# Two merge panels go from single FP32 products to three split ones, four remainders go to GpSimd, and the last panel is cut by columns

## The chip, the cores and the metric

The kernel runs on the 8 cores of one Trainium2 chip. Every core computes 128 of the 1024 tokens, without exchange between cores. The metric is the device time in microseconds of the slowest core. All rows of the trace are from one profiled execution, on its slowest core.

## What is computed

One decoder layer and a final norm: sparse attention with three branches (compressed, selected, window) and a pooling mixer, merged by sigmoid gates, then an output projection and a squared-ReLU MLP. Cut to what matters here:

```python
h = rmsnorm(x, norm1_g)
proj = h @ w_in                        # q, keys and values, gates, u_pool, merge
merge = sigmoid(proj[..., o_merge:]).reshape(B, S, 2, 1024)
a = nsa_attention(q, ..., gates) @ w_attn_proj
b = pool_mixer(u_pool, w_pool, pool_scale) @ w_pool_proj
x = x + (merge[..., 0, :] * a + merge[..., 1, :] * b) @ w_out
h = rmsnorm(x, norm2_g)
x = x + square(relu(h @ w_ff1)) @ w_ff2
return rmsnorm(x, final_g)
```

All data are float32. The merge columns of `w_in` are 2048 wide: four panels of 512 columns.

## The kernel before

**Panels and quarters.** The weights come as panels of 1024 rows x 512 columns (or the same size the other way), each in four quarters (n, j) of 512 KB, 128 x 1024 in SBUF, which is two steps of 128 rows each. Panel numbers: PU (pooling input), PM to PM+3 (the four merge panels), PAB and PAB+1 (the mixers' projections, pooling and attention), PO and PO+1 (output projection), and from PF on 16 panels of the MLP, up and down alternating. SyncE loads the quarters in the order of the list `ORDER` into five raw slots, `w_raw`; a slot's quarter is loaded again once the products of the panel five before are done (semaphore `pan_mm`).

**Split products.** A weight quarter is split in two parts of the fast type FP32R: ScalarE casts it (`split_hi`, L543, tile `w_hi`), VectorE subtracts (`split_lo`, L378, `w_lo`, written over `w_raw`). I call the second the remainder. TensorE then makes three products for each step: high by high, high by low, low by high (`three`, L1166 to L1168). `w_hi` has eight places, which quarters take in turn; `hi_at` says which, and `wait_hi_free` whose products have to be done first. `hi_done` and `lo_done` count quarters in the order `SPLIT`.

**Unsplit products.** Merge panels PM+1 to PM+3 (`whole`) are multiplied as they are, in plain FP32, with the own tokens `own_f` (L1404 in `merge_quarter`). They have no cast and no remainder.

**Stages around the change.** Attention goes in two groups g = 0, 1 of four heads. In each group VectorE adds the masks to the scores and takes their maxima (`slc_masked`, L878, and `win_masked`, L869), ScalarE takes exponentials (L640), VectorE scales the rows by the softmax weights (`scaled`, L914). Then a loop of NB = 14 blocks i: TensorE transposes four tiles (`turn`, L1435), ScalarE casts them (`probs_hi`, L543, tile `pth`), VectorE takes their remainder (`probs_lo`, L953, tile `ptl`, one operand in PSUM), and TensorE multiplies with the values (`products`, L1447 and L1448), two blocks behind. There are three buffers of each. The transposes of a group start when all its selected rows are scaled. The order on each engine is written out by hand: merge quarters stand between score products and transposes (PM+2 ahead of the second group's transposes, together with the first quarter of PM+3; PM+3's others after blocks 1, 3 and 5), casts and remainders of the mixer quarters are put into both loops by lists of i, such as `if i in (2, 4, 5, 6)`. `out_half` and `out_sum` (L961) close a group.

After the second loop TensorE does the eight mixer quarters in `MIX_ORDER`, the outputs, and the MLP.

**The end.** The last down panel is multiplied in two halves of 512 columns, one after the other, into PSUM banks 6 and 7. For each half VectorE forms `x2` (L1149) and `y_out` (L1152), ScalarE the sum of squares (L759); then root, reciprocal and the last scaling, one half on each engine (L1160, L765), and two stores.

**GpSimd** had until now only the pooling windows (L529 to L538), some 9 us between 105 and 115, and small work at the start.

Of the kernel before, what the change touches and what calls it, by code (L numbers as in the profile page):

```python
# [98 lines left out]
def build_program(nc):
# [25 lines left out]
    with ctx:  # L125
# [219 lines left out]
        def wait_hi_free(eng, n, j):  # L345
# [8 lines left out]
            elif n == PM:  # L354
                if j < 3:
                    eng.wait_ge(v_mm, TT - FAR)
                else:
                    wait_quarter_free(eng, PU, 0)
            elif n == PAB:
                if j < 3:  # L360
                    wait_quarter_free(eng, PU, j + 1)
# [149 lines left out]
        def _(pool):  # L511
# [26 lines left out]
            pool.tensor_tensor(pooled[:], pooled[:], u[:, :, HALO:], ALU.subtract).then_inc(pooled_done, 1)  # L538

        @block.scalar  # L540
        def _(act):
# [162 lines left out]
            win_exponentials(7)  # L704
            for i in range(NB):
# [51 lines left out]
            for h in range(2):  # L757
                act.wait_ge(x2_done, h + 1)
                nc.scalar.activation(sq_junk[:, h], x2[:, h], ACT.Square, accum_out=sum3[:, h:h + 1]).then_inc(sum3_done, 1)  # L759
            act.wait_ge(sum3_done, 2)  # L760
            act.wait_ge(sum3_first, 1)
            nc.scalar.activation(rms3[:], sum3[:, 1:2], ACT.Sqrt, scale=1.0 / D, bias=sum3[:, 0:1]).then_inc(rms3_done, 1)
# [901 lines left out]
```

## Time and profile before

| | |
|---|---|
| two runs shown | 303.75 and 302.19 us, median 302.97 |
| profiled execution | 301.75 us (span of the slowest core 300.0) |
| spans of the eight cores | 296.7 to 300.0 us |
| busy TensorE | 284.1 us, 95% of the span |
| busy VectorE | 236.4 us, 79% |
| busy ScalarE | 187.6 us, 63% |
| busy GpSimd | 11.0 us, 4% |
| mean granted TensorE clock of that core | 0.984 of full speed |
| DMA | 66.17 MB, mean 221 GB/s |

An engine's share over the span is a mean over stages with different limits, so the stages are read one by one. A matmul's recorded duration holds its passage through the array; what one costs in a row of them is the distance from start to start. The times in the rows below are from the start of the span.

### The profile page before, as it was taken

The page shows a single profiled execution, that of the slowest core. Times are in us where ns is not written, and L with a number is a line of the kernel's source. Part 1 is how long each engine was busy: PE and PEld are TensorE (multiplying, and loading weights), DVE is VectorE, ACT ScalarE, POOL GpSimd, SP SyncE. Part 2 cuts the span into 40 slices and gives each one's busy share as a digit, 9 for nine tenths or more (in the row PEclk, how much of TensorE's full clock was granted, in tenths as well). Part 3 has the DMA queues.
Part 4 walks back from the last instruction along what each step waited for, and adds up shares of the span by engine and source line. Part 5 has one row for each costly group of instructions (what it writes and reads, how often), then busy time and mean ns, then how long its engine had stood idle before and what let it go on. Part 6 is the DMA issues. An engine that isn't in the chain of part 4 may idle for free.

```text
span 300.0 us, 3923 instructions; the slowest of 8 cores (296.7 to 300.0 us)
## 1 busy us (share of the span) xinstructions
PE 284.1 (95%) x1397; PEld 226.0 (75%) x1397; DVE 236.4 (79%) x365; ACT 187.6 (63%) x290; POOL 11.0 (4%) x16
## 2 busy tenths in 40 slices
PE   8999999999998987997999999999999999999992
PEld 8767887989997964684556676776788888888771
DVE  0499952998548896998859837988999889888983
ACT  2899521436538438678475584784976968777833
POOL 0002000000000082000000000000000000000000
PEclk9999959999999999999999999999999999999998
DMA  6999950059507999940496059999999999999401
GB/s 98 302 333 315 327 184 0 1 151 235 211 2 178 287 323 303 284 168 1 109 256 265 0 127 267 290 352 300 303 329 317 349 274 367 308 319 321 193 2 70
DMA packets 19826, 66.17 MB, mean 221 GB/s; under 512 B 2592, under 2 KB 2784, under 8 KB 19680
## 3 DMA queue, kind: packets, MB, share of 16 engines
q1 hardware_dynamic: 19808, 65.93, 71.5%
q8 instruction: 11, 0.18, 0.3%
q14 instruction: 7, 0.06, 0.1%
HBM read 65.40 MB, written 0.52 MB: 220 GB/s over the span
## 4 chain that ended last, share of the span: by engine, by line
PE 65%; DVE 22%; ACT 4%; DMA 3%; issue 3%; SPq 1%; ACTq 0%; DVEq 0%
PE ps L1166 16%; PE ps L1167 15%; PE ps L1168 15%; DVE w_lo L378 6%; PE ps L1404 5%; DVE ptl L953 4%; DMA x_raw<-x_t 3%; DVE prob L878 2%; DVE prob L914 2%; PE ps L1187 1%; PE ps L1435 1%; PE ps L1212 1%; PE ps L1214 1%; PE ps L1220 1%; PE ps L1276 1%
## 5 line engine op out<-in xcount | busy, mean ns | idle before, releaser
L378 DVE TENSOR_TENSOR w_lo<-w_raw,w_hi 128x1024 fp32r<-128x1024 f32 x92 | 108.1, 1221 | 1.0 <-ACT w_hi L543 0.8
L543 ACT ACTIVATE w_hi<-w_raw 128x1024 fp32r<-128x1024 f32 x92 | 92.4, 1055 | 9.2 <-PE ps L1168 5.8
L640 ACT ACTIVATE prob<-prob,shift 128x1024 f32<-128x1024 f32 (+2 forms) x24 | 18.5, 770 | 15.6 <-DVE shift L894 8.3
L1166 PE MATMUL ps<-w_hi,x1Th 128*128 128x512 f32 x64 | 26.2, 409 | 0.7 <-DVE w_lo L378 0.7
L1166 PE MATMUL ps<-w_hi,hTh 128*128 128x512 f32 x64 | 25.5, 399 | 0.3 <-DVE hTl L1123 0.3
L1168 PE MATMUL ps<-w_hi,x1Tl 128*128 128x512 f32 x64 | 25.4, 397 | 0.0
L1167 PE MATMUL ps<-w_lo,x1Th 128*128 128x512 f32 x64 | 25.3, 395 | 0.0
L1167 PE MATMUL ps<-w_lo,hTh 128*128 128x512 f32 x64 | 25.2, 393 | 0.0
L1168 PE MATMUL ps<-w_hi,hTl 128*128 128x512 f32 x64 | 25.2, 393 | 0.0
L543 ACT ACTIVATE pth<-ps 128x512 fp32r<-128x512 f32 (+1 forms) x28 | 16.5, 597 | 12.0 <-PE ps L1435 11.7
L1404 PE MATMUL ps<-w_raw,own_f 128*128 128x512 f32 x48 | 22.4, 596 | 1.0 <-DVE top L869 1.0
L953 DVE TENSOR_TENSOR ptl<-ps,pth 128x512 fp32r<-128x512 f32 (+1 forms) x28 | 18.7, 684 | 4.0 <-ACT pth L543 3.9
L1435 PEld LDWEIGHTS ps<-ident_sb,prob 128*128 128x128 f32 (+1 forms) x112 | 13.5, 138 | 7.2 <-issue 4.6
L1435 PE MATMUL ps<-ident_sb,prob 128*128 128x128 f32 (+1 forms) x112 | 16.7, 273 | 0.6 <-ACT tz L662 0.6
L1404 PEld LDWEIGHTS ps<-w_raw,own_f 128*128 128x128 f32 x48 | 8.6, 190 | 8.5 <-issue 6.4
L1166 PEld LDWEIGHTS ps<-w_hi,hTh 128*128 128x128 f32 x64 | 12.1, 188 | 3.7 <-DVE hTl L1123 0.8
L1166 PEld LDWEIGHTS ps<-w_hi,x1Th 128*128 128x128 f32 x64 | 12.1, 188 | 3.6 <-DVE w_lo L378 1.1
L1168 PEld LDWEIGHTS ps<-w_hi,x1Tl 128*128 128x128 f32 x64 | 12.1, 189 | 2.9
L1168 PEld LDWEIGHTS ps<-w_hi,hTl 128*128 128x128 f32 x64 | 12.0, 188 | 2.8
L1167 PEld LDWEIGHTS ps<-w_lo,x1Th 128*128 128x128 f32 x64 | 12.1, 189 | 2.5
L1167 PEld LDWEIGHTS ps<-w_lo,hTh 128*128 128x128 f32 x64 | 12.0, 188 | 2.6
L1212 PE MATMUL ps<-x_hi,w_ka_hi 128*128 128x512 f32 x32 | 12.9, 404 | 1.1 <-DVE w_ka_lo L378 0.5
(216 smaller groups left out, 607.3 us busy)
## 6 DMA issues: line engine op xcount, KB each, us to landing
w_raw<-w_panels SPq DMA_DIRECT2D x104, 512.0 KB, 15.9
x_raw<-x_t SPq DMA_DIRECT2D x7, 512.0 KB, 11.5
w_v_raw<-w_v SPq DMA_DIRECT2D x4, 280.0 KB, 11.7
w_ka_raw<-w_k SPq DMA_DIRECT2D x4, 256.0 KB, 10.9
w_kb_raw<-w_k SPq DMA_DIRECT2D x4, 256.0 KB, 15.2
w<-w SPq DMA_DIRECT2D x1, 1024.0 KB, 10.3
mask_sb<-mask SPq DMA_DIRECT2D x1, 608.0 KB, 15.5
x_raw<-x_t SPq DMA_DIRECT2D x2, 256.0 KB, 7.5
```

The source lines that it names most:

```text
L378: eng.tensor_tensor(lo_of(n)[:, j], raw_of(n)[:, j], hi_of(n)[:, hi_at(n, j)].bitcast(F32), ALU.subtract).then_inc(lo_done, 1)
L543: return nc.scalar.activation(dst, src, ACT.Copy)
L640: return nc.scalar.activation(row, row, ACT.Exp, scale=slope(h), bias=shift[:, h, branch:branch + 1], accum_out=esum[:, h, branch:branch + 1])
L878: dve.tensor_tensor_reduce(out=prob[:, h % GR, 0:S].rearrange("p (b n) -> p b n", b=2), in0=slc_banks(h), in1=mask[:, MASK_SLC:MASK_SLC + ...
L914: dve.tensor_scalar(row, row, weight[:, h, branch:branch + 1], None, ALU.mult).then_inc(done, 1)
L953: dve.tensor_tensor(ptl_parts[B % TURN_BUFS][0:n], turn_bank(B)[0:n], pth[0:n, B % TURN_BUFS].bitcast(F32), ALU.subtract).then_inc(pt_lo, 1)
L1166: nc.tensor.matmul(dst, a_hi, b_hi, start=first, stop=False, skip_group_check=True)
L1167: nc.tensor.matmul(dst, a_hi, b_lo, start=False, stop=False, skip_group_check=True)
L1168: return nc.tensor.matmul(dst, a_lo, b_hi, start=False, stop=last, skip_group_check=True)
L1212: nc.tensor.matmul(ps[:, 2 * i + c], pan(hi_of(PKA), PKA, hi_at(PKA, j), s, w, KCOLS), x_hi[:, k, src], start=k == 0, stop=False, skip_gro ...
L1404: last = nc.tensor.matmul(merge_bank(m), own_f[:, k], pan(raw_of(PM + m), PM + m, j, s), start=k == 0, stop=k == KT - 1, skip_group_check= ...
L1435: last = nc.tensor.transpose(turn_bank(B)[0:n, r * P:(r + 1) * P], prob[:, r, col:col + n], ident[:])
```

## The change

Merge panels PM+2 and PM+3 are split and multiplied with `own` in three products; PM+1 stays unsplit. ScalarE gets eight casts, and the casts of the mixer quarters move out of the first loop: its four places now hold PM+2, PM+3's four stand between the groups, and all eight mixer casts stand in the second loop. VectorE's remainders follow in the same way, but those of the last four mixer quarters in `MIX_ORDER` go to GpSimd, after its pooling windows, with a semaphore of their own. The eight places of `w_hi` are now a plain ring in the order of `SPLIT` from PM+2 on.

The last down panel is multiplied in column pieces of 512, 256 and 256 into banks 6, 0 and 1, and x1's second half takes up bank 7 beforehand; the last scaling is cut 640 (VectorE) to 384 (ScalarE).

```diff
 def whole(n):
-    return PM < n < PAB
+    return n == PM + 1
 SPLIT = [q for q in ORDER if not whole(q[0])]
+FIRST_RING = SPLIT.index((PM + 2, 0))
+PLACES = (1, 2, 3, 4, 5, 6, 0, 7)
+def lo_engine(n, j):
+    return "pool" if (n, j) in [(PAB + h, i) for h, i in MIX_ORDER[4:]] else "vector"
...
         def hi_at(n, j):
-            if n <= PU:
-                return j
-            if n == PM:
-                return (4, 5, 6, 0)[j]
-            return (4 + j) if (n - PAB) % 2 else (1, 2, 3, 0)[j]
+            return j if n <= PU else (4, 5, 6, 0)[j] if n == PM else PLACES[(SPLIT.index((n, j)) - FIRST_RING) % 8]
...
+            elif n > PM:
+                turn = SPLIT.index((n, j)) - FIRST_RING
+                if turn < 8:
+                    before = [(PU, 1), (PU, 2), (PU, 3), (PM, 0), (PM, 1), (PM, 2), (PM, 3), (PM + 1, 3)][turn]
                 else:
-                    wait_quarter_free(eng, PM, 3)
...
+                    before = SPLIT[FIRST_RING + turn - 8]
+                wait_quarter_free(eng, *before)
...
             pool.tensor_tensor(pooled[:], pooled[:], u[:, :, HALO:], ALU.subtract).then_inc(pooled_done, 1)
+            for h, j in MIX_ORDER[4:]:
+                split_lo(pool, PAB + h, j)
...
             for i in range(NB):
                 probs_hi(0, i)
...
-                if i in (2, 4, 5, 6):
-                    q = (2, 4, 5, 6).index(i)
-                    split_mine(mixers[q:q + 1])
-            split_mine(mixers[4:5])
+                if i in (2, 4, 6, 11):
+                    q = (2, 4, 6, 11).index(i)
+                    split_mine(panel(PM + 2)[q:q + 1])
             out_half(0)
+            split_mine(panel(PM + 3)[:1])
             win_exponentials(4)
+            split_mine(panel(PM + 3)[1:2])
             win_exponentials(5)
+            split_mine(panel(PM + 3)[2:3])
             win_exponentials(6)
             gates_tanh(2)
             win_exponentials(7)
+            split_mine(panel(PM + 3)[3:])
             for i in range(NB):
                 probs_hi(1, i)
...
-                if i in (1, 3, 6):
-                    q = 5 + (1, 3, 6).index(i)
+                if i in (0, 1, 2, 3, 5, 6, 7, 8):
+                    q = (0, 1, 2, 3, 5, 6, 7, 8).index(i)
                     split_mine(mixers[q:q + 1])
...
             for i in range(NB):
                 probs_lo(0, i)
...
-                if i in (3, 5, 6, 12):
-                    q = (3, 5, 6, 12).index(i)
-                    los(mixers[q:q + 1])
+                if i in (3, 6, 11, 12):
+                    q = (3, 6, 11, 12).index(i)
+                    los(panel(PM + 2)[q:q + 1])
...
             out_sum(0)
+            los(panel(PM + 3)[:1])
             win_masked(5)
             scaled(5, SLC, 0, S, slc_ready)
             win_masked(6)
             scaled(6, SLC, 0, S, slc_ready)
+            los(panel(PM + 3)[1:2])
             win_masked(7)
             scaled(7, SLC, 0, S, slc_ready)
+            los(panel(PM + 3)[2:3])
             for i in range(NB):
                 probs_lo(1, i)
                 if i == 0:
                     out_lo(0)
+                    los(panel(PM + 3)[3:])
...
-                if i in (1, 3, 6, 8):
-                    q = 4 + (1, 3, 6, 8).index(i)
+                if i in (1, 3, 5, 6):
+                    q = (1, 3, 5, 6).index(i)
                     los(mixers[q:q + 1])
...
+            wait_quarter_free(dve, DOWN_AT[FJ - 2], 3)
+            dve.scalar_tensor_tensor(x1[:, 1], ps[:, 7], inv2[:], x1[:, 1], ALU.mult, ALU.add).then_inc(inv2_step, 1)
+            for i, cut in enumerate(LAST_CUTS):
+                dve.wait_ge(inv2_step, 4)
+                dve.wait_ge(pan_mm, quarter_mm(N_PAN - 1, i))
...
-                if m == 0:
+                if not whole(PM + m):
                     own_quarter(merge_bank(m), PM + m, j)
                     return
```

How this moves instructions is seen best in rows of the program's order. The first place is VectorE at the start of the second group's loop: `prob` from L914 (L939 after) are scaled rows, `ptl` the remainders of transposed blocks, `oTl` the first group's output. Before:

```order
L914 TENSOR_SCALAR prob<-prob,weight 128x1024
L953 TENSOR_TENSOR ptl_125<-ps,pth 128x512 [waits pt_hi]
L966 TENSOR_TENSOR oTl<-att,oTh 128x256 [waits oT_hi]
L953 TENSOR_TENSOR ptl_123<-ps,pth 128x512 [waits pt_hi]
L905 RECIPROCAL weight<-esum 128x4x2 [waits win_exp]
L907 TENSOR_TENSOR weight<-weight,gates 128x4x2 [waits weight_step]
L378 TENSOR_TENSOR w_lo_71<-w_raw_66,w_hi 128x1024 [waits hi_done,weight_step]
```

and after:

```order
L939 TENSOR_SCALAR prob<-prob,weight 128x1024
L390 TENSOR_TENSOR w_lo_75<-w_raw_70,w_hi 128x1024 [waits hi_done]
L978 TENSOR_TENSOR ptl_125<-ps,pth 128x512 [waits pt_hi]
L991 TENSOR_TENSOR oTl<-att,oTh 128x256 [waits oT_hi]
L390 TENSOR_TENSOR w_lo_75<-w_raw_70,w_hi 128x1024 [waits hi_done]
L978 TENSOR_TENSOR ptl_123<-ps,pth 128x512 [waits pt_hi]
L930 RECIPROCAL weight<-esum 128x4x2 [waits win_exp]
L932 TENSOR_TENSOR weight<-weight,gates 128x4x2 [waits weight_step]
L390 TENSOR_TENSOR w_lo_71<-w_raw_66,w_hi 128x1024 [waits hi_done,weight_step]
```

Two remainders of PM+3 (`w_lo_75`) now stand ahead of the second block's `ptl`; two more stand earlier, after `out_sum` and after the scaled row of head 6.

The second place is ScalarE at the same point, from the last exponential (`prob`, 128x64) through the casts of the first transposed blocks (`pth`). Before:

```order
L640 ACTIVATE prob,esum<-prob,shift 128x64
L543 ACTIVATE pth<-ps 128x512 [waits pv_mm,turned]
L543 ACTIVATE oTh<-att 128x256 [waits o_sum]
L543 ACTIVATE pth<-ps 128x512 [waits pv_mm,turned]
L543 ACTIVATE w_hi<-w_raw_66 128x1024 [waits pan_mm,raw_ld0_3]
L543 ACTIVATE pth<-ps 128x512 [waits pv_mm,turned] x2
L543 ACTIVATE w_hi<-w_raw_67 128x1024 [waits pan_mm,raw_ld1_2]
```

and after:

```order
L660 ACTIVATE prob,esum<-prob,shift 128x64
L563 ACTIVATE w_hi<-w_raw_70 128x1024 [waits pan_mm,raw_ld4_3]
L563 ACTIVATE pth<-ps 128x512 [waits pv_mm,turned]
L563 ACTIVATE oTh<-att 128x256 [waits o_sum]
L563 ACTIVATE w_hi<-w_raw_66 128x1024 [waits pan_mm,raw_ld0_0]
L563 ACTIVATE pth<-ps 128x512 [waits pv_mm,turned]
L563 ACTIVATE w_hi<-w_raw_66 128x1024 [waits pan_mm,raw_ld0_1]
L563 ACTIVATE pth<-ps 128x512 [waits pv_mm,turned]
L563 ACTIVATE w_hi<-w_raw_67 128x1024 [waits pan_mm,raw_ld1_0]
```

The first `pth` now has a cast of PM+3 ahead of it, and each of the next ones a cast of a mixer quarter.

The third place is the end of GpSimd's program, from its last pooling windows on (`pooled`). Before:

```order
L536 TENSOR_TENSOR pooled<-win_a,inv_count_sb 128x128 [waits pool_step]
L537 TENSOR_TENSOR pooled<-win_b,inv_count_sb 128x128 [waits pool_step]
L538 TENSOR_TENSOR pooled<-pooled,u 128x512 [waits pool_step]
L125 UNCONDITIONAL_BRANCH
```

and after:

```order
L554 TENSOR_TENSOR pooled<-win_b,inv_count_sb 128x128 [waits pool_step]
L555 TENSOR_TENSOR pooled<-pooled,u 128x512 [waits pool_step]
L390 TENSOR_TENSOR w_lo_71<-w_raw_66,w_hi 128x1024 [waits hi_done] x2
L390 TENSOR_TENSOR w_lo_72<-w_raw_67,w_hi 128x1024 [waits hi_done] x2
L137 UNCONDITIONAL_BRANCH
```

Four remainders of mixer quarters follow, each behind its own cast.

## Rows read from the trace of the kernel before

**Rows 1.** Windows: length; busy PE, PEld, DVE, ACT, POOL (instructions); PEclk, DMA, GB/s.

```profile
118.00:131.00 13.00, 12.95 (x62) 8.79 (x63) 11.95 (x25) 9.68 (x18) 0.00 (x0) 1.00 0.93 306
131.00:141.50 10.50, 8.71 (x47) 6.26 (x45) 10.36 (x21) 8.73 (x15) 0.00 (x0) 1.00 0.07 25
141.50:153.50 12.00, 12.00 (x38) 6.55 (x39) 8.13 (x28) 5.80 (x18) 0.00 (x0) 1.00 0.53 127
...
205.50:290.40 84.90, 84.58 (x377) 67.74 (x378) 77.86 (x78) 63.07 (x72) 0.00 (x0) 1.00 0.89 290
```

**Rows 2.** Chain that ended last, in order of time: start, us, what.

```profile
143.77 3.46 PE ps L1404 x8
```

**Rows 3.** Timeline of PE, split products of 256 and 512 columns: start, us, instruction.

```profile
73.42 0.28 PE L1166 MATMUL ps<-w_v_hi,x_hi 128*128 128x256 f32 x1
...
75.90 0.28 PE L1166 MATMUL ps<-w_v_hi,x_hi 128*128 128x256 f32 x1
...
291.20 0.39 PE L1166 MATMUL ps<-w_hi,hTh 128*128 128x512 f32 x1
...
293.74 0.40 PE L1168 MATMUL ps<-w_hi,hTl 128*128 128x512 f32 x1
```

**Rows 4.** Timeline from the second group's first masked scores to its last block.

```profile
143.26 0.82 DVE L869 CUSTOM_DVE_ANT_0 prob<-ps,mask_sb 128x640 f32<-128x640 f32 x1 [1.53 <-PE ps L1379]
...
145.01 0.85 DVE L961 TENSOR_TENSOR att<-ps,o_low 64x256 f32<-64x256 f32 x2
...
151.54 0.75 DVE L914 TENSOR_SCALAR prob<-prob,weight 128x1024 f32<-128x1024 f32 x1
...
152.66 0.82 ACT L640 ACTIVATE prob<-prob,shift 128x640 f32<-128x640 f32 x1
...
153.59 1.04 PE L1435 MATMUL ps<-ident_sb,prob 128*128 128x128 f32 x8
...
154.23 0.60 ACT L543 ACTIVATE pth<-ps 128x512 fp32r<-128x512 f32 x1 [0.33 <-PE ps L1435]
...
154.86 0.69 DVE L953 TENSOR_TENSOR ptl<-ps,pth 128x512 fp32r<-128x512 f32 x1 [2.57 <-ACT pth L543]
...
172.05 0.68 DVE L953 TENSOR_TENSOR ptl<-ps,pth 64x512 fp32r<-64x512 f32 x1 [0.21 <-ACT pth L543]
```

**Rows 5.** DVE by line and shape, 141 to 176: busy, mean ns | idle before.

```profile
L953 DVE TENSOR_TENSOR ptl<-ps,pth 128x512 fp32r<-128x512 f32 x13 | 8.7, 685 | 3.7 <-ACT pth L543 3.7
L378 DVE TENSOR_TENSOR w_lo<-w_raw,w_hi 128x1024 fp32r<-128x1024 f32 x4 | 4.9, 1218 | 0.0
```

**Rows 6.** Timeline, remainders and casts of outputs back to back.

```profile
189.98 4.62 DVE L378 TENSOR_TENSOR w_lo<-w_raw,w_hi 128x1024 fp32r<-128x1024 f32 x4
...
197.00 3.91 ACT L543 ACTIVATE w_hi<-w_raw 128x1024 fp32r<-128x1024 f32 x4
```

**Rows 7.** Timeline of GpSimd and VectorE during the pooling windows, and once without GpSimd.

```profile
105.87 1.14 POOL L530 TENSOR_TENSOR win_a<-u 128x572 f32<-128x572 f32 x1
...
106.54 1.55 DVE L378 TENSOR_TENSOR w_lo<-w_raw,w_hi 128x1024 fp32r<-128x1024 f32 x1
...
107.09 1.75 POOL L531 TENSOR_TENSOR win_b<-win_a 128x423 f32<-128x423 f32 x1
...
109.46 0.65 POOL L533 TENSOR_TENSOR win_a<-win_b 128x274 f32<-128x274 f32 x1
...
109.52 0.60 DVE L907 TENSOR_TENSOR weight<-weight,gates 128x4 f32<-128x4 f32 x1
...
141.56 0.17 DVE L907 TENSOR_TENSOR weight<-weight,gates 128x4 f32<-128x4 f32 x1
```

**Rows 8.** Timeline of the last residual, square and scaling.

```profile
294.17 0.75 DVE L1149 SCALAR_TENSOR_TENSOR x<-ps,inv,x 128x512 f32<-128x512 f32 x1 [0.98 <-PE ps L1168]
...
294.96 0.63 ACT L759 ACTIVATE sq_junk<-x 128x512 f32<-128x512 f32 x1 [1.95 <-DVE x L1149]
...
296.24 0.72 ACT L765 ACTIVATE y_out<-y_out,rms 128x512 f32<-128x512 f32 x1 [0.23 <-DVE rms L1157]
```

More of the change, by code:

```diff
@@ L87, in whole, with lo_count @@
 def whole(n):
-    return PM < n < PAB
+    return n == PM + 1
 SPLIT = [q for q in ORDER if not whole(q[0])]
+FIRST_RING = SPLIT.index((PM + 2, 0))
+PLACES = (1, 2, 3, 4, 5, 6, 0, 7)
 def split_count(n, j):
     return SPLIT.index((n, j)) + 1
+def lo_engine(n, j):
+    return "pool" if (n, j) in [(PAB + h, i) for h, i in MIX_ORDER[4:]] else "vector"
+def lo_count(n, j):
+    mine = [q for q in SPLIT if lo_engine(*q) == lo_engine(n, j)]
+    return mine.index((n, j)) + 1
 def build_program(nc):
@@ L226, in build_program @@
         inv2, _ = place("inv2", [P, 1])
-        sum3, _ = place("sum3", [P, 2])
+        sum3, _ = place("sum3", [P, 3])
         rms3, _ = place("rms3", [P, 1])
@@ L436, in turn_bank, with last_bank @@
             return ps[:, TURN_BANKS[B % TURN_BUFS]]
+        def last_bank(i):
+            return ps[:, (6, 0, 1)[i], 0:LAST_CUTS[i].stop - LAST_CUTS[i].start]
         def slope(h):
@@ L506, in _ @@
                 sp.wait_ge(y_done[h], 1)
-                sp.dma_start(out[:, h * HALF:(h + 1) * HALF], y_out[:, h]).then_inc(out_st, 16)
+                cut = Y_CUTS[h]
+                sp.dma_start(out[:, cut], y_out[:, cut]).then_inc(out_st, 16)
             sp.wait_ge(out_st, 32)
@@ L704, in _ @@
             win_exponentials(7)
+            split_mine(panel(PM + 3)[3:])
+            mixers = ORDER[ORDER.index((PAB, 0)):ORDER.index((PO, 0))]
             for i in range(NB):
@@ L755, in _ @@
                     split_mine(panel(UP_AT[j + 2])[:2])
[L757 to L762, printed above, removed]
+            for i, cut in enumerate(LAST_CUTS):
+                act.wait_ge(x2_done, i + 1)
+                nc.scalar.activation(sq_junk[:].rearrange("p h n -> p (h n)")[:, cut], x2[:, cut], ACT.Square,
+                                     accum_out=sum3[:, i:i + 1]).then_inc(sum3_done, 1)
+            act.wait_ge(sum3_done, 3)
+            act.wait_ge(sum3_first, 2)
+            nc.scalar.activation(rms3[:], sum3[:, 2:3], ACT.Sqrt, scale=1.0 / D, bias=sum3[:, 1:2]).then_inc(rms3_done, 1)
             act.wait_ge(rstd3_done, 1)
-            act.wait_ge(gained, 2)
-            nc.scalar.activation(y_out[:, 1], y_out[:, 1], ACT.Copy, scale=rms3[:]).then_inc(y_done[1], 1)
+            act.wait_ge(gained, 3)
+            nc.scalar.activation(y_out[:, Y_CUTS[1]], y_out[:, Y_CUTS[1]], ACT.Copy, scale=rms3[:]).then_inc(y_done[1], 1)
         @block.vector
@@ L773, in los @@
                 for n, j in quarters:
+                    assert lo_engine(n, j) == "vector"
                     split_lo(dve, n, j)
@@ L1050, in _ @@
             scaled(6, SLC, 0, S, slc_ready)
+            los(panel(PM + 3)[1:2])
             win_masked(7)
             scaled(7, SLC, 0, S, slc_ready)
+            los(panel(PM + 3)[2:3])
+            mixers = ORDER[ORDER.index((PAB, 0)):ORDER.index((PO, 0))]
             for i in range(NB):
@@ L1555, in down, with last_down @@
                     last = three(ps[:, 6 + h], hTh[:, j % 2, k], hTl[:, j % 2, k], pan(hi_of(n), n, hi_at(n, k), h), pan(lo_of(n), n, k, h),
-                                 j == 0 and k == 0, last_panel and k == 3)
-                    if (k == 3) if last_panel else (h == 1):
+                                 j == 0 and k == 0, False)
+                    if h == 1:
                         last.then_inc(pan_mm, 1)
+            def last_down():
+                j, n = FJ - 1, N_PAN - 1
+                pe.wait_ge(hT_lo, j + 1)
+                for i, cut in enumerate(LAST_CUTS):
+                    h, w = cut.start // HALF, slice(cut.start % HALF, cut.start % HALF + cut.stop - cut.start)
+                    for k in range(4):
+                        wait_quarter(n, k)
+                        last = three(last_bank(i), hTh[:, j % 2, k], hTl[:, j % 2, k], pan(hi_of(n), n, hi_at(n, k), h, w),
+                                     pan(lo_of(n), n, k, h, w), i > 0 and k == 0, k == 3)
+                    last.then_inc(pan_mm, 1)
             def by_rows(tiles):
@@ L1579, in _ @@
             down(FJ - 2, by_rows(range(2, 4)))
-            down(FJ - 1, [(h, k) for h in range(2) for k in range(4)])
+            last_down()
 def core_constants(core):
```

45 lines of the change are left out of this document (22 added, 23 removed).

## The prediction

> **What bounds the kernel now.** I read the windows first, then the chain in order of time, then the timeline at the places that the change touches. Each window row gives its length and then the busy time of PE, PEld, DVE, ACT and POOL [rows 1]. From 118 to 131 TensorE is busy 12.95 of 13.00 us; from 131 to 141.5 VectorE takes over with 10.36 of 10.50; from 141.5 to 153.5 TensorE leads again (12.00 of 12.00), with VectorE at 8.13 and ScalarE at 5.80. The MLP, 205.5 to 290.4, has TensorE busy 84.58 of 84.90: a delay or a gain ahead of it passes through to the end. The change lies almost wholly between 131 and 174, plus the last 10 us. Two engines have to be followed there, not one.
>
> **What the split saves on TensorE.** In the chain eight records of the unsplit merge product (two records for each of four k-steps) take 3.46 us, 0.865 a step [rows 2]. A split product follows its forerunner after 0.231 us (eleven pitches between the two 512-column rows, 2.54 us), so three are 0.69 [rows 3]. Panels PM+2 and PM+3 have 16 steps: 16 x (0.865 - 0.69) = 2.8 us less TensorE work. Ten of the steps (all of PM+2 and the first quarter of PM+3) stand ahead of the second group's first transposes, worth 1.75; six, worth 1.05, among the transposes.
>
> **What it adds.** Eight casts on ScalarE; eight remainders, of which VectorE keeps four net, since four mixer remainders go to GpSimd. Back to back a VectorE remainder costs 1.13 us (four in 4.62, one alone 1.22) and a cast 0.95 (four in 3.91, the last running about 1.05) [rows 5, 6].
>
> *First group's loop.* VectorE does four remainders here before and after, at i = 3, 5, 6, 12 before and 3, 6, 11, 12 now. So one moves from the stretch that TensorE bounds into the one that VectorE bounds. It costs 1.13 there, less some 0.2 that VectorE starts its masked scores earlier: +0.9 (from 0, if VectorE's order leaves it slack, to 1.13).
>
> *Between the groups.* VectorE's run before: first masked scores of the second group at 143.26, `out_sum` at 145.01 (so masked and scaled rows of one head take 1.75), 0.85 for `out_sum`, last scaled row 151.54 to 152.29 [rows 4]. TensorE gets to the transposes at 153.59, so VectorE has 1.3 us of slack. Now two remainders stand ahead of that last scaled row. VectorE's run is then 4 x 1.75 + 0.85 + 2 x 1.13 = 10.1 us, starting at 143.26 + 0.9: it ends at 154.3. TensorE, with its saving, is there at 153.59 + 0.9 - 1.75 = 152.7, and waits 1.5 us. The transposes start at about 154.3, 0.7 later than before, and the 1.75 us are gone. A third remainder follows on VectorE (154.3 to 155.4), with no cost yet.
>
> *Start of the second group's loop.* ScalarE's last exponentials came at 152.66, 1.1 after the scaled row's start at 151.54, and the first `pth` at 154.23 [rows 4]. Now the scaled row starts at 153.5, the exponentials some 0.2 to 0.3 later, 153.8; they hold 1.25 (0.82, 0.33 and the readouts), then the cast of PM+3's last quarter 0.95, which the `pth` cast is queued behind: 156.0 to 156.6. VectorE's first `ptl` moves from 154.86 to 156.6, +1.75.
>
> *The loop.* VectorE went from 154.86 to 172.73 (start of the last `ptl` 172.05, 0.68 long) [rows 4]: 17.9 us. Its waits for `pth` from 141 to 176 are 3.7 us [rows 5], of which 2.57 lie ahead of the first `ptl`, so about 1.1 in the loop can be recovered. One remainder more, 1.13: the loop takes 17.9 to 19.0 us and ends between 174.5 and 175.6. I take **+2.6** for all steps so far (between 1.8 and 2.9), since ScalarE's eight casts in place of three (4.75 us more, ahead of `pth` 1 to 9) will not leave the recoverable waits whole. TensorE's other 1.05 us lies inside these waits.
>
> **GpSimd's four remainders.** No 128x1024 operation of GpSimd is in the trace. Its 274-element one took 0.65 us and its 572-element one 1.14 [rows 7]: 1.64 ns an element between them, so 1.14 + 452 x 0.00164 = 1.9 us for 1024, an estimate (below: not under the 1.14 of the row with 572; above: 4.2, by the 1.75 us for 423 elements of a row that was held up). The first of the four casts that GpSimd waits for ends about 164.5 (156.0, then six `pth` at 0.55, `oTh` 0.4, five casts at 0.95). TensorE needs the first remainder after the loop and four mixer quarters, 176 + 4 x 6 x 0.231 = 181.5, and one more each 1.4 us: 17 to 21 us for 7.6 us of work. Were that cover gone, TensorE would wait for the difference.
>
> What matters is whom they hold up. While GpSimd's 274-element operation ran, from 109.46 to 110.11, a VectorE operation on four elements that otherwise takes 0.17 us took 0.60 and ended at 110.12, with GpSimd's; a remainder beside the 572-element one took 1.55 in place of 1.22, and GpSimd's next took 1.75 until that remainder had ended [rows 7]. So operations of the two on operands in SBUF take turns whole. The `ptl` reads PSUM and goes on; the scaled rows and remainders do not. In the loop VectorE has, after 164.5, two pairs of scaled rows and two remainders left, mixed with `ptl`. I see three catches: each time VectorE runs one `ptl` (0.65) beside a GpSimd operation, then waits for the rest, 1.9 - 0.65 = 1.25. VectorE is the loop's bound, so all of it lands on the end: **+3.75** (from 0, if GpSimd always comes second, to 5.7, three whole operations).
> The Trainium skill (SBUF — State Buffer, Who interferes with whom) says that the second to issue blocks fully until the first is done, for a VectorE instruction with two SBUF inputs against a GpSimd one that reads SBUF; the row above ends within 0.01 us of the rule.
> The Trainium skill (GPSIMD Engine Reference, Elementwise — side-by-side cycle accounting) has 4497 ns for 2048 fp32 elements; half of it, an estimate of 2.25 us, would make each catch 0.35 longer and the sum 308.5.
>
> **The tail.** Before, the second half's residual starts at 294.17 (0.75), its square at 294.96 (0.63), the last scaling at 296.24 (0.72) [rows 8]. With 256 columns the residual saves about 0.33 and the square 0.25; the last scaling, 384 columns in place of 512, 0.15. TensorE pays nothing for it: 256 columns follow each other after 0.118 us (21 pitches in 2.48) [rows 3], half of 0.231 to within 0.05 us over 24 products. The pre-add of x1 goes where VectorE waits for TensorE's first piece. **-0.6** (between -0.3 and -0.8).
>
> The ring of eight cast places frees some places one quarter earlier; I cost it at nothing (a gain of 0.3 at most, a third of a cast), since TensorE bounds the stages after the loop.
>
> **Sum.** 301.75 (the profiled execution) + 2.6 + 3.75 - 0.6 = **307.5 us**. The two runs shown have a median of 302.97, 1.2 above that execution, so against the median it is +1.5%.
>
> **Rivals.**
> *GpSimd mostly beside* (0.24): GpSimd's operations wait for VectorE, not the other way. For it: its 423-element operation waited for a remainder. Against it: VectorE issues a `ptl` between its SBUF operations, which is when GpSimd gets in. One catch or none: 301.75 + 2.6 - 0.6 + 0 to 1.25, about 304.3.
> *TensorE's saving stays* (0.18): VectorE and ScalarE hide the added work, and 2.8 + 0.6 come off: 298.4; with half of it 300. For it: both are busy only 8.13 and 5.80 of 12.00 us before the loop [rows 1]. Against it: slack of 1.3 us against 2.26 us of work ahead of one scaled row.
> *Slower by over 2%* (0.18): GpSimd gets in between the two pieces of a scaled row too, so VectorE waits whole operations: 301.75 + 2.6 + 5.7 - 0.6 = 309.5. It decides from about 2.1 us for a GpSimd remainder, or from a fourth catch.
> The change does what it says in the order of instructions; that is no rival.
>
> **How the numbers follow.** Forecast 0.40, its own range 305.5 to 309; the rivals as above. The range 300.5 to 310.5 leaves out most of the saving rival and the top of the last: under 2 in 10. 2% (about what a measurement of this kernel can tell from no change) is 6 us: slower needs 309.0, which the last rival mostly passes and the forecast's top touches: 0.20. Faster needs 296.9, below every case: 0.02. Same: 0.78.
>
> **What would show it.** Right: TensorE idle over 1 us ahead of the second group's first transposes; that loop 2 to 6 us longer; scaled rows and remainders on VectorE in it of 1.5 us and more while GpSimd runs; the last piece to the end 0.6 shorter. Wrong: no VectorE operation stretched in that loop (then the 3.75 fall); the transposes starting before 153 (then the steps before them fall); GpSimd remainders over 4 us, or TensorE waiting for them in the mixers.

## The result, and the profile after

The changed kernel takes **312.97 us** (median of 11 runs, 311.74 to 315.5) beside 303.15 for the kernel before (10 runs): ratio **1.033** [1.030, 1.036], so 9 to 11 us slower. The forecast was 307.5 with "within 2%" as the likeliest case: the time lies above its range, on the side of the last rival. The profiled execution has a span of 311.8 us on its slowest core, core 3.

I read it by stages that begin and end at the same instruction in both kernels: GpSimd's first pooling operation on `u`; the last `ptl` (64 rows) of the first group's loop; the first and the last `ptl` of the second group's loop; the first and the last `hid` of the MLP (VectorE's hidden rows). In the stages on both sides of the second loop's start the cores differ, and TensorE's granted clock there is below 1.00 (in the loop 0.86 on core 0 and 0.80 on core 3), so two columns stand for after.

| stage | before | after, core 0 | after, core 3 | forecast |
|---|---|---|---|---|
| pooling to end of first loop | 35.30 | 36.17 | 36.17 | 36.2 |
| to the second loop's first `ptl` | 14.10 | 14.99 | 15.39 | 14.9 |
| second loop | 17.19 | 24.67 | 25.84 | 21.8 |
| to the first `hid` | 37.20 | 37.19 | 37.20 | 37.2 |
| MLP, first to last `hid` | 74.86 to 76.02 | 74.88 | 74.86 | 74.9 |
| last product's start to the span's end | 6.26 | | 5.72 | 5.7 |

Most of the loss is one stage, the second loop: 7.4 to 8.7 us over the eight cores. The first stage brings 0.87, the second 0.9 to 2.4. Windows on core 3, from ahead of that loop to the MLP (columns as in [rows 1]):

```profile
144.50:156.50 12.00, 11.57 (x48) 9.25 (x48) 10.18 (x29) 8.55 (x19) 0.00 (x0) 0.86 0.43 129
156.50:166.90 10.40, 9.50 (x53) 7.60 (x54) 9.37 (x17) 9.50 (x17) 0.51 (x1) 1.00 0.87 308
166.90:171.30 4.40, 1.29 (x10) 0.88 (x7) 4.40 (x4) 2.98 (x4) 4.27 (x3) 1.00 0.00 0
171.30:176.90 5.60, 3.31 (x8) 1.94 (x9) 5.60 (x7) 1.54 (x2) 2.32 (x2) 0.55 0.00 0
176.90:180.40 3.50, 3.50 (x14) 2.79 (x13) 1.99 (x4) 1.20 (x2) 2.37 (x1) 0.50 0.00 0
180.40:185.10 4.70, 4.50 (x22) 3.17 (x20) 2.76 (x4) 1.79 (x3) 0.00 (x0) 0.82 0.02 3
...
217.50:302.00 84.50, 83.92 (x376) 67.50 (x377) 77.52 (x79) 62.75 (x72) 0.00 (x0) 1.00 0.87 292
```

From 166.9 to 171.3 VectorE and GpSimd are both busy throughout, with four and three instructions, and TensorE has 1.29 us of work. Behind that, TensorE's granted clock is 0.55, 0.50 and 0.82: for most of 171.3 to 180.4 it is at the lower level, 1.2 GHz. The MLP row of this core is as full as before.

The places of [rows 4], now on VectorE, with the rows that answer to [rows 5]:

```profile
146.12 0.82 DVE L894 CUSTOM_DVE_ANT_0 prob<-ps,mask_sb 128x640 f32<-128x640 f32 x1 [2.10 <-PE ps L1418]
...
155.61 0.75 DVE L939 TENSOR_SCALAR prob<-prob,weight 128x1024 f32<-128x1024 f32 x1
...
158.45 0.69 DVE L978 TENSOR_TENSOR ptl<-ps,pth 128x512 fp32r<-128x512 f32 x1 [0.96 <-ACT pth L563]
...
184.29 0.68 DVE L978 TENSOR_TENSOR ptl<-ps,pth 64x512 fp32r<-64x512 f32 x1 [0.21 <-ACT pth L563]
```

```profile
L390 DVE TENSOR_TENSOR w_lo<-w_raw,w_hi 128x1024 fp32r<-128x1024 f32 x10 | 12.2, 1218 | 0.1
L978 DVE TENSOR_TENSOR ptl<-ps,pth 128x512 fp32r<-128x512 f32 x14 | 9.5, 685 | 4.1 <-ACT pth L563 4.1
```

From the first masked score to the end of the last scaled row VectorE needs 156.36 - 146.12 = 10.2 us, as worked out (10.1). It does ten remainders from 141 to 185, none of them longer than before, and its waits for `pth` have not shrunk.

The next fence is the timeline of those two engines, GpSimd's operations taken one by one:

```profile
165.14 1.22 DVE L390 TENSOR_TENSOR w_lo<-w_raw,w_hi 128x1024 fp32r<-128x1024 f32 x1
166.28 0.69 DVE L978 TENSOR_TENSOR ptl<-ps,pth 128x512 fp32r<-128x512 f32 x1
166.39 2.37 POOL L390 TENSOR_TENSOR w_lo<-w_raw,w_hi 128x1024 fp32r<-128x1024 f32 x1 [50.69 <-ACT w_hi L563]
166.88 2.23 DVE L939 TENSOR_SCALAR prob<-prob,weight 128x640 f32<-128x640 f32 x1
168.89 2.42 POOL L390 TENSOR_TENSOR w_lo<-w_raw,w_hi 128x1024 fp32r<-128x1024 f32 x1
169.03 2.33 DVE L939 TENSOR_SCALAR prob<-prob,weight 128x64 f32<-128x64 f32 x1
171.27 2.35 POOL L390 TENSOR_TENSOR w_lo<-w_raw,w_hi 128x1024 fp32r<-128x1024 f32 x1
171.28 0.68 DVE L978 TENSOR_TENSOR ptl<-ps,pth 128x512 fp32r<-128x512 f32 x1
171.88 2.10 DVE L939 TENSOR_SCALAR prob<-prob,weight 128x640 f32<-128x640 f32 x1
...
174.06 1.21 DVE L390 TENSOR_TENSOR w_lo<-w_raw,w_hi 128x1024 fp32r<-128x1024 f32 x1
```

A scaled row of this branch is two instructions, 640 columns and 64. The first starts at 166.88, has to wait until GpSimd's remainder ends at 168.76, and is done at 169.11. By then GpSimd's next remainder has begun (168.89) and goes first, and the 64 columns, a few hundredths of the work, take 2.33 us. The third remainder catches the next pair. The `ptl` of 171.28, with one operand in PSUM, takes 0.68 beside GpSimd, as ever; the remainder of VectorE at 174.06 comes when GpSimd is done.
The Trainium skill (SBUF — State Buffer, Who interferes with whom) has it so: an instruction of VectorE with at most one SBUF input outside the two-port modes does not contend, and in a two-port mode, which `tensor_scalar` can enter, whoever issues first has the shared ports for the whole instruction; the `ptl` row and the two scaled-row pieces agree.

What this does behind VectorE, on TensorE, and for comparison the pairs as the same timeline gives them before and during GpSimd's remainders:

```profile
163.30 0.71 DVE L939 TENSOR_SCALAR prob<-prob,weight 128x640 f32<-128x640 f32 x2
...
166.88 4.48 DVE L939 TENSOR_SCALAR prob<-prob,weight 128x640 f32<-128x640 f32 x2
...
171.88 2.26 DVE L939 TENSOR_SCALAR prob<-prob,weight 128x640 f32<-128x640 f32 x2
```

```profile
167.59 0.60 PE L1474 MATMUL ps<-ident_sb,prob 128*128 128x128 f32 x4
172.01 0.80 PE L1486 MATMUL ps<-pth,vS 128*128 128x512 f32 x1 [3.82 <-DVE ptl L978]
172.60 0.63 PE L1487 MATMUL ps<-ptl,vS 128*128 128x512 f32 x1
174.19 1.11 PE L1474 MATMUL ps<-ident_sb,prob 128*128 128x128 f32 x4 [0.96 <-DVE prob L939]
```

The pairs cost 3.77 and 1.55 more than 0.71, together 5.32 us. TensorE waits 3.82 us for the `ptl` queued behind the first pair, and its next transposes take 1.11 where four took 0.60.

**The tail** answers to [rows 8] (VectorE, ScalarE):

```profile
306.47 0.48 DVE L1181 SCALAR_TENSOR_TENSOR x<-ps,inv,x 128x256 f32<-128x256 f32 x1 [0.26 <-PE ps L1207]
...
308.05 0.55 DVE L1199 TENSOR_SCALAR y_out<-y_out,rms 128x640 f32<-128x640 f32 x1
```

```profile
306.99 0.42 ACT L782 ACTIVATE sq_junk<-x 128x256 f32<-128x256 f32 x1 [0.69 <-DVE x L1181]
...
308.05 0.61 ACT L789 ACTIVATE y_out<-y_out,rms 128x384 f32<-128x384 f32 x1 [0.23 <-DVE rms L1196]
```

0.75 became 0.48, 0.63 became 0.42, 0.72 became 0.61.

### The profile page after: what moved, and what is told of

It reads as the page before. It is cut to its first block, busy times and chain, and to the rows that moved or that the text cites. A ratio compares the mean times of both kernels' runs of the same rounds, so it can differ in the third digit from the quotient of the medians.

```text
span 311.8 us, 4007 instructions; the slowest of 8 cores (305.8 to 311.8 us)
## 1 busy us (share of the span) xinstructions
PE 287.3 (92%) x1425; PEld 233.8 (75%) x1425; DVE 247.3 (79%) x373; ACT 194.3 (62%) x300; POOL 18.5 (6%) x20
## 4 chain that ended last, share of the span: by engine, by line
PE 66%; DVE 24%; ACT 4%; DMA 3%; issue 3%; SPq 0%; ACTq 0%; DVEq 0%
PE ps L1205 15%; PE ps L1207 14%; PE ps L1206 14%; DVE w_lo L390 7%; DVE prob L939 4%; DVE ptl L978 3%; DMA x_raw<-x_t 3%; PE ps L1251 3%; PE ps L1253 3%; PE ps L1259 2%; DVE prob L894 2%; DVE prob L903 2%; PE ps L1474 2%; PE ps L1443 2%; PE ps L1226 1%
## 5 line engine op out<-in xcount | busy, mean ns | idle before, releaser
L390 DVE TENSOR_TENSOR w_lo<-w_raw,w_hi 128x1024 fp32r<-128x1024 f32 x96 | 112.9, 1222 | 0.5 <-ACT w_hi L563 0.3
L563 ACT ACTIVATE w_hi<-w_raw 128x1024 fp32r<-128x1024 f32 x100 | 100.1, 1053 | 5.1 <-DMA w_raw<-w_panels 3.2
L660 ACT ACTIVATE prob<-prob,shift 128x1024 f32<-128x1024 f32 (+2 forms) x24 | 18.5, 771 | 14.9 <-DVE shift L919 7.6
L1205 PE MATMUL ps<-w_hi,hTh 128*128 128x512 f32 (+1 forms) x68 | 26.2, 385 | 0.3 <-DVE hTl L1152 0.3
L1206 PE MATMUL ps<-w_lo,hTh 128*128 128x512 f32 (+1 forms) x68 | 25.8, 380 | 0.0
L1207 PE MATMUL ps<-w_hi,hTl 128*128 128x512 f32 (+1 forms) x68 | 25.8, 379 | 0.0
L1474 PEld LDWEIGHTS ps<-ident_sb,prob 128*128 128x128 f32 (+1 forms) x112 | 14.9, 151 | 8.5 <-issue 3.4
L1474 PE MATMUL ps<-ident_sb,prob 128*128 128x128 f32 (+1 forms) x112 | 18.6, 295 | 2.0 <-DVE prob L939 1.4
L939 DVE TENSOR_SCALAR prob<-prob,weight 128x1024 f32<-128x1024 f32 (+2 forms) x24 | 17.5, 755 | 0.0
L1207 PEld LDWEIGHTS ps<-w_hi,hTl 128*128 128x128 f32 x68 | 12.8, 188 | 2.7
L1207 PEld LDWEIGHTS ps<-w_hi,x1Tl 128*128 128x128 f32 x64 | 12.1, 188 | 2.9
L808 DVE SCALAR_TENSOR_TENSOR x_lo<-x_raw,cols_sb,x_hi 128x1024 fp32r<-128x1024 f32 (+1 forms) x9 | 10.5, 1163 | 4.5 <-ACT sq L582 4.5
L1206 PEld LDWEIGHTS ps<-w_lo,x1Th 128*128 128x128 f32 x64 | 12.1, 189 | 2.5
```

The source lines that it names most:

```text
L390: eng.tensor_tensor(lo_of(n)[:, j], raw_of(n)[:, j], hi_of(n)[:, hi_at(n, j)].bitcast(F32), ALU.subtract).then_inc(lo_done[lo_engine(n, j) ...
L563: return nc.scalar.activation(dst, src, ACT.Copy)
L660: return nc.scalar.activation(row, row, ACT.Exp, scale=slope(h), bias=shift[:, h, branch:branch + 1], accum_out=esum[:, h, branch:branch + 1])
L808: dve.scalar_tensor_tensor(x_lo[:, k, tokens], x_raw[:, k, tokens], cols[:, C_G1 + k:C_G1 + k + 1], x_hi[:, k, tokens].bitcast(F32), ALU.m ...
L939: dve.tensor_scalar(row, row, weight[:, h, branch:branch + 1], None, ALU.mult).then_inc(done, 1)
L1205: nc.tensor.matmul(dst, a_hi, b_hi, start=first, stop=False, skip_group_check=True)
```

## The experiments

The theory after the result: GpSimd's remainders meet VectorE's scaled rows, and TensorE's clock falls behind the wait. The rivals: the added casts and VectorE remainders lengthen the loop by themselves; or the clock's fall is the main loss. Every ratio below is to the kernel before, run on the same chip. (The kernels of e5, e8 and e11 had also run on a chip on which the kernel before itself took 312.65 us. They took 313.38, 312.8 and 320.09 there, at a granted clock of 0.89 to 0.98 in the MLP, so these times are left aside. The second loop agreed: 18.4 us in the first, 23.8 to 24.3 in the last.)

**e5: GpSimd late.** One line ahead of GpSimd's loop:

```diff
+            pool.wait_ge(lo_done["vector"], lo_count(PAB + MIX_ORDER[3][0], MIX_ORDER[3][1]))
             for h, j in MIX_ORDER[4:]:
                 split_lo(pool, PAB + h, j)
```

> The changed kernel with one wait ahead of GpSimd's four remainders: they start only when VectorE has done its last mixer remainder, so they no longer run beside the scaled rows. Theory A (GpSimd's remainders and VectorE's two-piece scaled rows take turns on SBUF, and TensorE's clock falls behind that): the second loop, from its first to its last 'ptl', takes about 18.4 us in place of 25.8, all pairs of scaled rows about 0.71 us each, and 5.5 to 7.5 us come off the whole: 305 to 307.5 us beside 303 for the kernel before, ratio 1.007 to 1.015. Theory B (the added casts and VectorE remainders hold the loop up): loop 23 us or more and ratio 1.025 or more. If TensorE has to wait for GpSimd in the mixers because of the later start, the stage from the last 'ptl' to the MLP's first 'hid' is longer than 37.2 us by that wait.

Measured: 307.22 us, ratio 1.013 [1.010, 1.016]. The loop takes 18.42 us on the six cores that keep the whole clock in it (20.03 on the two at 0.91), every pair 0.71, and the stage to the first `hid` 37.2. Its GpSimd row (timeline, core 2) begins 13.3 us after the first `ptl`:

```profile
168.82 9.41 POOL L390 TENSOR_TENSOR w_lo<-w_raw,w_hi 128x1024 fp32r<-128x1024 f32 x4 [56.31 <-DVE w_lo L390]
```

The last two pairs and the last `ptl` of that core, on VectorE:

```profile
163.95 0.71 DVE L940 TENSOR_SCALAR prob<-prob,weight 128x640 f32<-128x640 f32 x2
...
165.17 0.71 DVE L940 TENSOR_SCALAR prob<-prob,weight 128x640 f32<-128x640 f32 x2
...
173.95 0.68 DVE L979 TENSOR_TENSOR ptl<-ps,pth 64x512 fp32r<-64x512 f32 x1 [0.21 <-ACT pth L564]
```

So the same four remainders, 13 us into the loop in place of 8, do not lengthen the stage behind it (37.2). 1.033 against 1.013: about 6 us of the 10 are the meeting of GpSimd and the scaled rows, with what follows from it.

**e11: the clock alone.** The changed kernel with unread products of TensorE in the two idle stretches:

```diff
+                def idle_products(count):
+                    pe.wait_ge(win_top, 2 * HEADS)
+                    for _ in range(count):
+                        nc.tensor.matmul(ps[:, 0], yh[:, 0], kS[:, 0, 0:HALF], start=True, stop=True)
...
+                    if g and i == 8:
+                        idle_products(4)
...
+                    if g and i in (7, 8):
+                        idle_products(15 if i == 7 else 4)
```

> The changed kernel and 23 products of TensorE that nothing reads, in the two idle stretches of the second loop (15 of the output tile with the keys into bank 0 after one set of transposes, 8 around the next), so that it does not stand idle there. Theory: VectorE is held up as before (scaled pairs 4.5 and 2.3 us), but the granted clock in the loop stays at full speed and the loop takes 23.8 us in place of 24.6 to 25.8; 0.7 to 2 us less in all, ratio 1.026 to 1.031. Rival (the clock's fall lies in waits and costs nothing): loop 24.6 to 25.8 again, ratio 1.033 or above.

Measured: 313.07 us, ratio 1.031 [1.026, 1.035]; by time the two can't be told apart. By stages they can. The loop, as one window on core 0 of e11, and on core 3 of the changed kernel:

```profile
155.11:178.99 23.88, 21.27 (x110) 15.82 (x110) 22.49 (x29) 15.07 (x22) 9.99 (x4) 1.00 0.36 105
```

```profile
158.45:184.29 25.84, 19.51 (x87) 14.40 (x87) 22.45 (x30) 15.05 (x22) 9.48 (x4) 0.80 0.27 98
```

VectorE is busy 22.5 us in both, its pairs 4.58 and 2.29 in e11. With the clock held, the loop takes 23.83 to 23.88 on all eight cores; in the changed kernel 24.57 to 24.94 on the five at 0.86 and 25.56 to 25.84 on the three at 0.80. So the clock is worth 0.7 to 2.0 us, and the meeting itself 23.86 - 18.42 = 5.44, which the two pairs account for (5.32 in the changed kernel; 3.87 + 1.58 = 5.45 in e11).

**e9: the same work in small operations.** GpSimd's remainders as four pieces of 256 columns each, at the place that the change gave them (TensorE waits for four times the count):

```diff
             for h, j in MIX_ORDER[4:]:
-                split_lo(pool, PAB + h, j)
+                n = PAB + h
+                pool.wait_ge(hi_done, split_count(n, j))
+                for c in range(4):
+                    w = slice(c * 256, c * 256 + 256)
+                    pool.tensor_tensor(lo_of(n)[:, j, w], raw_of(n)[:, j, w],
+                                       hi_of(n)[:, hi_at(n, j), w].bitcast(F32),
+                                       ALU.subtract).then_inc(lo_done["pool"], 1)
```

> The changed kernel with each of GpSimd's four remainders in four pieces of 256 columns (one quarter of the size, four times as many), at the same place in the program. Theory A1 (VectorE waits, at each of its pieces, for the one GpSimd operation that runs, and no longer): GpSimd pieces about 0.65 us each, the two scaled-row pairs 0.71 + 2 x 0.65 = 1.4 to 2.1 us in place of 4.48 and 2.26, loop 19.5 to 21.5 us, ratio 1.013 to 1.023. Theory A2 (GpSimd's queue keeps the port as long as it has an operation ready, however small): pairs again 4 us and more, loop 24 to 26 us, ratio 1.03.

Measured: 308.2 us, ratio 1.015 [1.011, 1.020]; pairs 1.24 and 1.18 us, a little under what I expected; the loop 19.43 on the two cores that keep the clock, 20.3 to 21.3 on the others. VectorE and GpSimd around the two pairs (core 3):

```profile
162.56 1.23 DVE L945 TENSOR_SCALAR prob<-prob,weight 128x640 f32<-128x640 f32 x2
...
164.30 1.18 DVE L945 TENSOR_SCALAR prob<-prob,weight 128x640 f32<-128x640 f32 x2
165.41 1.21 DVE L390 TENSOR_TENSOR w_lo<-w_raw,w_hi 128x1024 fp32r<-128x1024 f32 x1
```

```profile
162.05 13.79 POOL L562 TENSOR_TENSOR w_lo<-w_raw,w_hi 128x256 fp32r<-128x256 f32 x16 [51.27 <-ACT w_hi L569]
...
165.40 1.81 POOL L562 TENSOR_TENSOR w_lo<-w_raw,w_hi 128x256 fp32r<-128x256 f32 x1
```

GpSimd works for 13.79 us on end, longer than in whole operations (9.6), and VectorE loses a fifth as much, 0.53 + 0.47 in place of 5.32. So what VectorE pays here goes by the length of the operation that it meets, not by the time that both are busy. The last rows show the other side: the GpSimd piece of 165.40, 1.81 us against a mean of 0.86, waits for VectorE's remainder, which goes through in its 1.21.

**e6: the first loop's places.** e5 with the lists of the first loop as in the kernel before:

```diff
-                if i in (2, 4, 6, 11):
+                if i in (2, 4, 5, 6):
...
-                if i in (3, 6, 11, 12):
+                if i in (3, 5, 6, 12):
```

> The kernel of e5_late_again, and the places of the casts and remainders in the first loop put back to those of the kernel before (casts after blocks 2, 4, 5, 6, remainders after 3, 5, 6, 12; now of panel PM+2). Theory (the remainder that moved from block 5 to block 11 is what makes VectorE late at the end of that loop, and TensorE's granted clock falls behind it): from the first pooling operation to the loop's last 'ptl' 35.3 us in place of 36.15, no stretch at half clock behind it, from there to the second group's first 'ptl' 14.4 to 14.6 us in place of 15.0 to 16, so 1 to 1.7 us less than e5_late_again. Rival (a remainder more in the first half makes the loop as late as one in the second): 36 us again and no difference from e5_late_again.

Measured: 305.53 us, ratio 1.007 [1.005, 1.010], 1.7 us under e5. The first stage is 35.30 again; the second 14.82 on seven cores (expected 14.4 to 14.6), with the whole clock. In e5 and in the changed kernel the clock in it is 0.79 to 0.89 and it takes 14.99 to 16.54. (The eighth, core 2, takes 15.26 at a clock of 0.89.) The place of one cast and one remainder thus cost 0.87 us and, with the clock behind it, about as much again. On core 0 of e6, at the whole clock, TensorE's wait that the prediction spoke of is plain to see:

```profile
149.92 0.39 PE L1208 MATMUL ps<-w_hi,own 128*128 128x512 f32 x1
151.78 1.09 PE L1475 MATMUL ps<-ident_sb,prob 128*128 128x128 f32 x8 [1.48 <-DVE prob L940]
```

**e7: one panel split.** PM+3 unsplit again, the first loop's places as before, the mixer casts behind it, GpSimd late, the tail as changed (the ring of places adapted to it). Cut to the main lines:

```diff
-    return n == PM + 1
+    return n in (PM + 1, PM + 3)
...
-                if i in (2, 4, 6, 11):
+                if i in (2, 4, 5, 6):
...
-            split_mine(panel(PM + 3)[:1])
+            split_mine(mixers[1:2])
...
-                if i in (0, 1, 2, 3, 5, 6, 7, 8):
+                if i in (1, 3, 6):
...
```

> Only panel PM+2 is split, PM+3 stays unsplit; the places in the first loop as in the kernel before, mixer casts moved later behind them, no remainder between the groups but those of the kernel before, GpSimd's four remainders only after VectorE's last one, the last panel in column pieces. Theory (the split saves TensorE 8 x 0.175 = 1.4 us ahead of the second group's transposes, and the remainders and casts of PM+3 between the groups and at the start of the second loop are what gave the saving back): up to the second loop's first 'ptl' 0.9 to 1.3 us less than before, second loop 17.2 to 17.8, tail 0.5 less, 301 to 302 us beside 303, ratio 0.993 to 0.998. Rival (VectorE and ScalarE bound the stretch between the groups whatever TensorE saves): only the tail's 0.5 comes off, ratio 0.998 to 1.000, or more where the four mixer casts between the groups delay the exponentials.

Measured: 301.69 us, ratio **0.994** [0.992, 0.996]: 0.6% under the kernel before, with an interval below 1, and under the changed one. To the second loop's first `ptl` 12.75 us in place of 14.10, the loop 17.17 to 17.20. TensorE's saving of eight steps (8 x 0.175 = 1.4) arrives almost whole (1.35) when no remainder is added ahead of the scaled rows. e6 minus e7 is what PM+3's split costs: 2.1 us ahead of the loop and 1.2 in it, for the eight steps that it saves (two ahead of the transposes, six among them).

**e8: the tail alone**, in the kernel before:

```diff
+        LAST_CUTS = (slice(0, HALF), slice(HALF, HALF + HALF // 2), slice(HALF + HALF // 2, D))
+        Y_CUTS = (slice(0, 640), slice(640, D))
...
-            down(FJ - 1, [(h, k) for h in range(2) for k in range(4)])
+            last_down()
```

> The kernel before with the last panel in column pieces alone (512, 256, 256, the bank 7 sum ahead, the last scaling cut 640 to 384). Theory: from the start of the last product to the end of the span 5.7 us in place of 6.3, all of it off the whole: ratio 0.9975 to 0.9985. Rival (the added instructions ahead of the last piece and the shorter products take it back): ratio 0.999 to 1.001.

Measured: 302.84 us, ratio 0.998 [0.996, 1.000], which alone excludes neither. On core 0 of each, the last product's start to the span's end is 301.1 - 295.40 = 5.70 in place of 299.5 - 293.27 = 6.23: 0.53 less.

**e10 and e12: no GpSimd.** The changed kernel and e7, each with all remainders on VectorE:

```diff
-    return "pool" if (n, j) in [(PAB + h, i) for h, i in MIX_ORDER[4:]] else "vector"
+    return "vector"
...
-            for h, j in MIX_ORDER[4:]:
-                split_lo(pool, PAB + h, j)
...
             out_lo(1)
+            los(mixers[4:])
```

> The changed kernel with no remainder on GpSimd: the last four mixer remainders are VectorE's again, right after the second group's output remainder ('out_lo'). Theory (GpSimd's part saves nothing, since VectorE has time after the loop while TensorE does the first four mixer quarters): loop 18.4 us, from its last 'ptl' to the MLP's first 'hid' 37.2 us as before, ratio 1.007 to 1.015, like e5_late_again. Rival (VectorE needs to be unloaded there, which is what GpSimd is for): that stage 1 to 4.5 us longer than 37.2, ratio 1.017 to 1.03.

> e7_one_panel (only PM+2 split, last panel in pieces) with the last four mixer remainders on VectorE, right after the second group's output remainder, and none on GpSimd. Theory: VectorE hides them beside the first mixer products, so the time is that of e7_one_panel, ratio 0.992 to 0.996. Rival (VectorE late for the mixers): the stage from the last 'ptl' to the MLP's first 'hid' longer than 37.2 us and ratio 0.998 or above.

Measured: e10 307.74 us, ratio 1.014 [1.009, 1.019], inside what I expected; e12 303.48, ratio 1.000 [0.998, 1.003], outside. e10's loop, without any GpSimd, takes 18.41 to 18.44 us at the whole clock, and every pair 0.71, as in e5. In both kernels the stage to the first `hid` is 38.85 us where the clock stays whole, 1.65 longer, and on some cores up to 40.3 with a clock of 0.96. My theory that GpSimd saves nothing falls. On TensorE of e10 (timeline, core 0) one wait holds it: VectorE, busy with mixer remainders, is late with the sum of the two sides:

```profile
186.65 0.66 PE L1530 MATMUL ps<-ident_sb,side_a 128*128 128x128 f32 x4 [1.84 <-DVE side_a L1105]
```

e12 against e7 shows it in the time: 1.000 against 0.994, some 1.9 us that GpSimd's remainders bring when they come after the scaled rows. e10 against e5 shows only 0.5 (307.74 and 307.22): in e5 the MLP takes up to 78.9 us on single cores, in e10 up to 76.3.

## Why the prediction was wrong

**The step that failed** is the term for GpSimd's remainders, +3.75. Its mechanism held: operations of the two engines take turns whole, VectorE runs a `ptl` beside GpSimd and then waits, and there were three catches. What was mis-sized is the remainder on GpSimd, 1.9 us by a line through the pooling rows of 274 and 572 columns, measured 2.35 to 2.42. It was the slope that failed: the first piece of e9, 256 columns, takes 0.73 us, so with 2.37 for 1024 a column costs 2.1 ns, where the line had 1.64. With 2.4 the same working gives 3 x (2.4 - 0.65) = 5.25, and the runs show 5.44. The sentence from the Trainium skill (GPSIMD Engine Reference, Elementwise — side-by-side cycle accounting) led to an estimate of 2.25, nearer than mine. I had named 2.1 us as the point from which slower decides, and held the estimate below it by a straight line from much smaller operations.

The working was also too mild in one place: the second piece of a pair has no `ptl` ahead of it, so it waits a whole operation, which is the last rival's mechanism. That rival (0.18, 309.5) had the sign and the mechanism, and was itself 3.5 us short on the run as a whole.

**A term that was missing** is TensorE's clock. I had written down waits as waits. Rows after show the granted clock at half behind the 3.82 us wait in the loop (0.7 to 2.0 us, e11) and behind the end of the first loop (up to 1.5 us on some cores, gone on seven of eight in e6). Before, one core of eight showed it: core 2 takes 15.71 us from the end of the first loop to the second group's first `ptl`, with a clock of 0.89, where the others take 14.10. The price of a fall, 1.6 us, was to be read there; I had followed the slowest core alone, and no bound took it in.

**What held.** First loop: forecast +0.9, measured +0.87. Between the groups: a wait of 1.5 us that takes the whole saving, 1.48 in e6; in the changed kernel the slowest core waits only 0.43 (the transposes come at 156.41, row below), as TensorE is late there by its clock (0.72 from 144 to 150). First `ptl`: forecast 14.94 us into its stage, 14.99 on the best cores, at a mean clock of 0.89 in it, and 14.82 at the whole clock (e6). The loop without GpSimd: forecast +0.85, measured +1.23 (e5), somewhat over. GpSimd's cover in the mixers: 37.2 us as before. The tail: -0.6 forecast, -0.54 by the rows. The ring of places at nothing: no wait of a cast for a place shows from 136 to 187.

```profile
156.41 1.09 PE L1474 MATMUL ps<-ident_sb,prob 128*128 128x128 f32 x8 [0.43 <-DVE prob L939]
```

**What else fell.** Remainders of VectorE were to be stretched to 1.5 us and more; they stay at 1.21 to 1.23, since each came when GpSimd was done, and in e9 it is GpSimd that waits. "GpSimd mostly beside" fell in the changed kernel and is what e5 makes of it. "TensorE's saving stays" fell for two panels and holds for one (e7).

**The sum by runs**, in us from the ratios, each to the kernel before at 303: the tail -0.6 and PM+2 alone -1.3 (e7: -1.9); with PM+3 as well +2.2 (e6); with the first loop's places +3.9 (e5); with GpSimd early +10.0 (the change). Beside the prediction: its steps and tail, forecast at +2.6 - 0.6 = +2.0, came to +3.9, part of it the clock; its GpSimd term, forecast at +3.75, to 10.0 - 3.9 = 6.1, the meeting (5.44) and the clock behind it. And the sum started from the profiled 301.75, 1.4 under the median of 303.15.

What stays open: the MLP takes 74.9 us on many cores, up to 76 before, 77.75 on core 5 of the changed kernel and up to 79 on single cores of e5 and e6, all at the whole clock. On the long cores ScalarE's casts wait for weights that have not landed: 12.1 us in all on core 2 of e5 (MLP 78.94), beside 3.0 on core 1 of the kernel before (74.86). Why they land later there no run shows, and it leaves about 1 us between the stages' sums and those ratios.

## What to carry to other kernels

Here the work moved to GpSimd lengthened nothing where VectorE had mostly `ptl` from PSUM to run meanwhile (e5), and 5.4 us where it had rows to scale from SBUF to SBUF: put such work behind those rows, or cut it into small operations (e9), as a row that meets one can wait for its whole length. An engine's saving is worth what the latest of the others lets through: one panel's split brought its 1.35 us, the second cost 3.3, 2.1 of it ahead of the loop, where its remainders stood ahead of the rows that TensorE waits for. And the wait on TensorE of 3.82 us was not over when the work came: price what follows such a wait at half clock too.

## What the hardware did that I had not expected

A scaled row of 64 columns took 2.33 us because another 128x1024 operation of GpSimd stood ready between it and the 640 columns before it. On the cores shown a remainder of 1024 columns took GpSimd 2.35 to 2.42 us in one piece and 13.79 / 4 = 3.45 in four, part of it waits for VectorE. TensorE's granted clock fell to 0.55 and 0.50 behind a stretch in which it was busy 1.29 of 4.40 us; and, between the loops, to 0.51 on core 2 of e6 (windows below) while core 0 of the same run, busy 3.75 us of the same window, kept 1.00:

```profile
136.00:141.50 5.50, 3.75 (x15) 2.17 (x15) 4.20 (x9) 3.80 (x8) 0.00 (x0) 0.96 0.00 0
141.50:144.50 3.00, 3.00 (x10) 2.43 (x10) 2.21 (x8) 1.91 (x4) 0.00 (x0) 0.51 0.00 0
```

So with the same program and 3.75 us of work in that window, one core pays and another does not: such a place has two prices.
